# Packed constants and long DMA rows at the start, moved buffers in the mixer, and another split of PSUM: a two-layer hybrid diffusion trunk on eight cores

## The diff under test

- Small constants are packed on the host into five tensors (`pack0` to `pack3` through SyncE, `packb` through GpSimd), one DMA each; `xT` is laid out so that a DMA brings four tiles of 512 in rows of 8 KB. `o_gv` and `o_sv` are written as 4 KB rows in place of rows of 512 bytes.
- `cs0` (rotary tables) and `kout0`, `vout0` (outputs of keys and values) change places, so the waits on these outputs go from `qs` to the first `n`. The second copy of the rotary tables goes to weight slot 3, loaded by GpSimd when mLSTM begins; the wait on the outputs of windowed attention goes from the first `hu` to the first `hF`.
- In global attention the scores have three banks and are made three units ahead; mLSTM and the rest have three. From windowed attention on, the split is as before (two and four).
- In mLSTM's later half the sum of both directions and the gated norm are done with four fused VectorE operations of 64 columns each, and the squares move to GpSimd.

```diff
-        d["xT"] = inp("xT", [D, T])
-        d["cvec"] = inp("cvec", [128, 8])
+        d["xT"] = inp("xT", [2, 128, 4096])
+        d["pack0"] = inp("pack0", [128, 208])
+        d["pack1"] = inp("pack1", [128, 908])
+        d["pack2"] = inp("pack2", [33, 1664])
+        d["pack3"] = inp("pack3", [128, 1268])
+        d["packb"] = inp("packb", [128, 1296])
...
     def sp_program(self):
-        xv = d["xT"].rearrange("(k p) t -> p k t", p=128)
-        SP.dma(self.cvec[:], d["cvec"]).then_inc(*self.landed("sp_cvec", 0))
-        SP.dma(self.gvec[:], d["gvec"]).then_inc(*self.landed("sp_gvec", 0))
-        for l in range(NL):
-            SP.dma(self.badaT[:, l, :], d["b_adaT"][l]).then_inc(*self.landed("sp_bada%d" % l, 0))
-        f = self.f
-        for nm, src, rows in (("feats", "featsT", 33), ("fw1", "fw1", 33), ("fvec", "fvec", 128), ("fw2", "fw2", 128), ("fw3", "fw3", 128), ("fb3", "fb3", 1), ("hwin", "hwin", 128)):
-            SP.dma(f[nm][0:rows, :], d[src]).then_inc(*self.landed("sp_filt", nm))
+        SP.dma(self.pack0[:], d["pack0"]).then_inc(*self.landed("sp_pack0", 0))
+        SP.dma(self.f["pack2"][0:33, :], d["pack2"]).then_inc(*self.landed("sp_pack2", 0))
+        SP.dma(self.f["pack1"][:, :], d["pack1"]).then_inc(*self.landed("sp_pack1", 0))
         for c in range(2):
             if c:
                 self.after(SP, ("slot3_in", ("mod", (0, 3))))
-            for k in range(0, 8, 2):
-                SP.dma(self.xT[:, k:k + 2, CH(c)], xv[:, k:k + 2, CH(c)]).then_inc(*self.landed("sp_xy%d" % (c * 4 + k // 2), "x"))
-        for nm in ("lp", "cflags", "tri", "ropeP", "ssel", "m0rep", "m0c"):
-            SP.dma(d["s_" + nm][:], d[nm]).then_inc(*self.landed("sp_const", nm))
-        SP.dma(self.ident_f[:], d["ident"]).then_inc(*self.landed("sp_const", "ident"))
+            for hf in range(2):
+                SP.dma(self.xT[:, c, hf * 4:hf * 4 + 4, :], R4(d["xT"][c, :, hf * 2048:hf * 2048 + 2048])).then_inc(*self.landed("sp_xy%d" % (c * 4 + hf), "x"))
+        SP.dma(self.pack3[:], d["pack3"]).then_inc(*self.landed("sp_pack3", 0))
...
     def pe_filters(self):
-        self.after(PE, ("sp_filt", "hwin"), ("pool_init", 0))
+        self.after(PE, ("sp_pack2", 0), ("sp_pack1", 0), ("pool_init", 0))
...
-        at(8192, (a, "cs0", [128, 2, T], F32))
+        at(8192, (a, "kout0", [128, T], F32), (a, "vout0", [128, 8, 128], F32))
         at(8192, (m, "hf", [128, 8, 256], F32))
-        at(qs0, (a, "kout0", [128, T], F32), (a, "vout0", [128, 8, 128], F32))
+        at(qs0, (a, "cs0", [128, 2, T], F32))
-        at(m0, (a, "cs1", [128, 2, T], F32))
+        a["cs1"] = self.slots[3].bitcast(F32).rearrange("p (a b) -> p a b", a=2)
...
     def mixer_steps(self, l):
-        out += [("s", 0, 0), ("s", 1, 0)]
+        out += [("s", 0, 0), ("s", 1, 0), ("s", 2, 0)]
         for n in range(len(U)):
-            if n + 2 < len(U):
-                if n + 2 == 80:
-                    out += ml + late
-                    ml, late = [], []
+            if n == 77:
+                out += ml + late
+                ml, late = [], []
+            if n < 77:
+                out.append(("s", n + 3, 0))
+            elif n >= 78 and n + 2 < len(U):
                 out.append(("s", n + 2, 0))
...
     def pe_mix(self, l):
+            if n < local_s:
+                return self.ring("ml3", (0, 1, 2), *freed)
             return self.ring("ml", self.ML, *freed)
...
-                pb = B["s", l, x] = self.ring("score", (4, 5), ("act_p", (l, x)))
+                pb = B["s", l, x] = self.ring("score%d" % g, ((3, 4, 5), (4, 5))[g], ("act_p", (l, x)))
...
     def act_mix(self, l):
                 if i == 1 and x == 0:
-                    self.after(ACT, ("dve_pre", (l, 11)), ("sp_out_k", (l, 1)), ("sp_out_v", (l, 1)))
+                    self.after(ACT, ("dve_pre", (l, 11)))
...
+                if x == 0:
+                    self.after(ACT, ("sp_out_k", (l, 1)), ("sp_out_v", (l, 1)))
                 ACT.wait_ge(*self.upto("pe_F", (l, x, 0)))
...
     def dve_mix(self, l):
                 if n % 8 == 0:
-                    self.after(DVE, ("sp_out_k", (l, 0)), ("sp_out_v", (l, 0)), ("act_kf", (l, 0, 1)))
+                    self.after(DVE, ("pool_t1", (l, 5)))
...
                 if i:
-                    DVE.wait_ge(*self.upto("dve_hn0", (l, x, i - 1)))
+                    DVE.wait_ge(*self.upto("dve_hn", (l, x, i - 1)))
+                else:
+                    self.after(DVE, ("sp_out_k", (l, 0)), ("sp_out_v", (l, 0)), ("act_kf", (l, 0, 1)))
...
-                    DVE.tt(tmp, nv[:, :, 0:64], rb, ALU.mult).then_inc(*self.done("dve_hn", (l, x, i)))
-                    self.alias["dve_hn0", (l, x, i)] = ("dve_hn", (l, x, i))
-                    self.after(DVE, ("dve_hn", (l, x, i)), ("dve_hn", (l, 1 - x, 7 - i)))
-                    DVE.tt(hv, hv, tmp, ALU.add).then_inc(*self.done("dve_hn1", (l, x, i)))
+                    DVE.wait_ge(*self.upto("dve_hn", (l, 1 - x, 7 - i)))
+                    for hh in range(4):
+                        y = DVE.stt(hv[:, hh, :], nv[:, hh, 0:64], rd[:, hh:hh + 1], hv[:, hh, :], ALU.mult, ALU.add)
+                    y.then_inc(*self.done("dve_hn", (l, x, i)))
...
     def pool_mix(self, l):
+            elif kind == "w" and i == 0:
+                if x == 0:
+                    self.load(("cs", l), d["ropeCS"], (3,), f32=True)
...
+                POOL.tt(m["sq1"][:, x, :], m["hf"][:, t, :], m["hf"][:, t, :], ALU.mult).then_inc(*self.done("pool_sq", (l, i, x)))
...
     def sp_mix(self, l):
-            SP.dma((d["o_gv"] if g == 0 else d["o_sv"])[l].rearrange("(t p) n -> p t n", p=128), a["vout%d" % g]).then_inc(*self.landed("sp_out_v", (l, g)))
+            SP.dma((d["o_gv"] if g == 0 else d["o_sv"])[l].rearrange("p (t n) -> p t n", t=8), a["vout%d" % g]).then_inc(*self.landed("sp_out_v", (l, g)))
...
-        self.after(SP, *self.ml_end(l))
-        SP.dma(a["cs1"], d["ropeCS"]).then_inc(*self.landed("sp_cs", (l, 1)))
```

More of the change, by code:

```diff
@@ L236, in declare @@
             d[nm] = inp(nm, shp)
[L237 to L244, removed]
+        for nm, shp in (("ropeCS", [128, 2 * T]), ("gmQ", [64, 2, T]), ("gmK", [64, 1280]), ("dftF", [3, 128, 4096]), ("dftG", [4, 128, 3072]),
+                        ("C0", [NL, 2, 128, 2, 65]), ("ckT", [NL, 2, 128, 256]), ("cv", [NL, 2, 128, 2, 2, 65])):
             d[nm] = inp(nm, shp)
-        for nm, shp in (("yT", [D, T]), ("o_gk", [NL, 128, T]), ("o_gv", [NL, T, 128]), ("o_sk", [NL, 128, T]),
-                        ("o_sv", [NL, T, 128]), ("o_C", [NL, 2, 4, 128, 2, 65]), ("o_m", [NL, 2, 4, 4])):
+        for nm, shp in (("yT", [D, T]), ("o_gk", [NL, 128, T]), ("o_gv", [NL, 128, T]), ("o_sk", [NL, 128, T]),
+                        ("o_sv", [NL, 128, T]), ("o_C", [NL, 2, 4, 128, 2, 65]), ("o_m", [NL, 2, 4, 4])):
             d[nm] = outp(nm, shp)
@@ L268, in declare @@
         self.rstd = sb("rstd", [128, 2, 512])
[L269 to L274, removed]
+        self.pack3, self.packb = sb("pack3", [128, 1268]), sb("packb", [128, 1296], BF16)
+        p3 = self.pack3
+        d["s_lp"] = p3[:, 0:608].rearrange("p (a b) -> p a b", a=NL)
+        d["s_cflags"], d["s_tri"], d["s_ropeP"] = p3[:, 608:612], p3[:, 612:868].rearrange("p (a b) -> p a b", a=2), p3[:, 868:996]
+        self.ident_f, d["s_m0rep"] = p3[:, 996:1124], p3[:, 1124:1132].rearrange("p (a b c) -> p a b c", a=NL, b=2)
+        d["s_ssel"], d["s_m0c"] = p3[:, 1132:1266], p3[:, 1266:1268]
+        self.ident_bf, self.blockones = self.packb[:, 0:128], self.packb[:, 128:256]
+        self.mc, self.smask = self.packb[:, 256:1040], self.packb[:, 1040:1296]
         self.ones_f = sb("ones_f", [128, 128])
@@ L292, in declare @@
         f = {}
-        for nm, shp, dt in (("z1", [128, T], F32), ("z2", [128, T], F32), ("rr", [128, T], F32), ("ii", [128, T], I32), ("feats", [128, T], F32),
-                            ("fw3", [128, 512], F32), ("fw1", [128, 128], F32), ("fw2", [128, 128], F32), ("fb3", [128, 512], F32),
-                            ("hwin", [128, 264], F32), ("fvec", [128, 4], F32), ("fs", [128, 4], F32)):
+        for nm, shp, dt in (("z1", [128, T], F32), ("z2", [128, T], F32), ("rr", [128, T], F32), ("ii", [128, T], I32), ("pack2", [128, 1664], F32),
+                            ("pack1", [128, 908], F32), ("fs", [128, 4], F32)):
             f[nm] = self.carve(shp, dt)
@@ L355, in ps2, with load @@
         return self.psum[:, b:b + 2, :].rearrange("p a b -> p (a b)")
-    def load(self, key, src, where=None):
+    def load(self, key, src, where=None, f32=False):
         i = min(where or range(len(self.slots)), key=lambda x: self.slot_turn.get(x, -1))
@@ L441, in x_in @@
         if tag == (0, 0):
-            return "sp_xy%d" % (c * 4 + k // 2), "x"
+            return "sp_xy%d" % (c * 4 + k // 4), "x"
         l, s = tag
@@ L452, in act_sq @@
         self.ACT.wait_ge(*self.upto(*self.x_in(tag, k, c)))
```

(101 more changed lines are left out.)

68 lines of the change are left out of this document (26 added, 42 removed), and 2 rows, old and new, of the table CHAIN.

## The computation

```python
def trunk_layer(x, mod, p, mixer):
    h = rmsnorm(x, p['g_ff1']) * (1 + part(1)) + part(0)
    x = x + 0.5 * part(2) * swiglu(h, p['w1_gate'], p['w1_up'], p['w1_down'])
    h = rmsnorm(x, p['g_mix']) * (1 + part(4)) + part(3)
    y, ctx_state = mixer(h)
    x = x + part(5) * y
    h = rmsnorm(x, p['g_ff2']) * (1 + part(7)) + part(6)
    return x + 0.5 * part(8) * swiglu(h, p['w2_gate'], p['w2_up'], p['w2_down']), ctx_state

def mix_context(h, p):
    aq, ak, av, ao, ai, af, bq, bk, bv, cq, ck, cv, du = split_in(h @ p['w_in'])
    ya, st_f, st_b = mlstm_bidir(aq, ak, av, ao, ai, af, zero, zero, p)     # two directions, 4 heads
    yb = attend_blocks(rmsnorm(bq), rmsnorm(bk), bv, None)                  # global attention
    yc = attend_blocks(cq, ck, cv, _sink(p['sinks']))                       # windowed for latents
    yd = hyena_mixer(du, p)                                                 # FFT long convolution
    return jnp.concatenate([ya, yb, yc, yd], -1) @ p['w_out'], (st_f, st_b, keys, values)

# mLSTM, per chunk and direction
s = (q @ k.T) * exp(dmat - mt)
num, den = s @ v + w_inter * (q @ C), sum(s) + w_inter * (q @ n)
hc = num / max(|den|, exp(-mt))
C, n = decay * C + (wk * k).T @ v, decay * n + sum(wk * k)
# after both directions
hs = h_f + rev(h_b);  hs = hs * rsqrt(mean(hs * hs) + EPS);  y = hs * g_mlstm * sigmoid(o)
```

## Baseline

| what | before |
|---|---|
| three timed runs, us | 1803.46, 1855.77, 2047.77 |
| the profiled execution's own time, us | 1804.73 |
| its span, slowest core (6), us | 1803.7 |
| spans of all cores, us | 1790.2 to 1803.7 |
| granted TensorE clock, mean of a core | 0.942 to 0.950 |
| PE busy | 1542.9 us, 86% |
| DVE, ACT, POOL busy | 35%, 33%, 10% |
| chain that ended last | PE 76%, DVE 6%, DMA 6%, ACT 6%, issue 5% |
| DMA | 160.74 MB, mean 89 GB/s |

### Profiler output for the unedited kernel

One profiled execution on the slowest core, in us unless ns is written; L12 is line 12 of the kernel. 1 busy time (PEld: TensorE's weight loads), 2 busy tenths in 40 slices (PEclk: granted clock), 3 DMA queues, 4 the chain that ended last, 5 costly groups with the idle time before them and its releaser, 6 DMA issues.

```text
span 1803.7 us, 26600 instructions; the slowest of 8 cores (1790.2 to 1803.7 us)
## 1 busy us (share of the span) xinstructions
PE 1542.9 (86%) x9496; PEld 765.3 (42%) x9496; DVE 624.7 (35%) x1290; ACT 592.2 (33%) x1077; POOL 173.4 (10%) x266
## 2 busy tenths in 40 slices
PE   0879999994666889999999999999566579999997
PEld 0234444452443444444444444445343344444443
DVE  0332121334575644221114121134566354511113
ACT  0251111353554443311115111155564343511114
POOL 1000000213011101000000000022111101000000
PEclk9999999997788999999999999999687799999999
DMA  9855842615222456996167774240202415952022
GB/s 155 187 94 94 144 77 49 119 21 99 57 55 49 97 94 120 171 166 126 29 105 146 132 141 82 46 95 1 59 10 49 94 36 102 176 94 49 1 49 94
DMA packets 38778, 160.74 MB, mean 89 GB/s; under 512 B 5423, under 2 KB 14040, under 8 KB 25338
## 3 DMA queue, kind: packets, MB, share of 16 engines
q0 software_dynamic: 23808, 139.61, 44.5%
q1 hardware_dynamic: 14842, 19.42, 3.6%
HBM read 289.16 MB, written 9.45 MB: 166 GB/s over the span
## 4 chain that ended last, share of the span: by engine, by line
PE 76%; DVE 6%; DMA 6%; ACT 6%; issue 5%; SPq 0%; DVEq 0%; ACTq 0%; POOL 0%; POOLq 0%
PE ps L71 76%; ACT sb_arena L77 3%; DMA sb_arena<-hwin 2%; DMA o_gv<-sb_arena 2%; DVE sb_arena L80 2%; DVE sb_Clo L90 1%; DVE sb_arena L90 1%; DMA o_sv<-sb_arena 1%; ACT sb_hT L77 1%; ACT sb_rstd L77 1%; DMA sb_arena<-ropeCS 1%; ACT sb_sqb L77 1%; DVE sb_arena L93 0%; ACT sb_f32s L77 0%; ACT L77 0%
## 5 line engine op out<-in xcount | busy, mean ns | idle before, releaser
L71 PE MATMUL ps<-sb_hT,sb_slot 128*128 128x512 bf16 x2432 | 545.7, 383 | 20.7 <-ACT sb_hT L77 14.2
L71 PE MATMUL ps<-sb_arena 128*128 128x512 bf16 (+5 forms) x2424 | 403.8, 312 | 128.0 <-ACT sb_arena L77 76.5
L77 ACT ACTIVATE sb_arena<-ps 128x512 bf16<-128x512 f32 (+6 forms) x556 | 289.2, 545 | 582.9 <-PE ps L71 579.6
L71 PEld LDWEIGHTS ps<-sb_hT,sb_slot 128*128 128x128 bf16 x2432 | 235.6, 99 | 304.1 <-issue 38.1
L71 PEld LDWEIGHTS ps<-sb_arena 128*128 128x128 bf16 (+1 forms) x2424 | 201.0, 104 | 329.1 <-issue 178.4
L80 DVE TENSOR_TENSOR sb_arena<-sb_arena,ps 128x512 bf16<-128x512 f32 (+1 forms) x208 | 126.1, 606 | 475.2 <-PE ps L71 469.9
L71 PE MATMUL ps<-sb_hT,sb_arena 128*128 128x512 bf16 x1088 | 237.1, 379 | 0.0
L77 ACT ACTIVATE sb_sqb<-sb_xT 128x512 bf16<-128x512 f32 x112 | 68.8, 625 | 330.5 <-DVE sb_xT L90 306.7
L90 DVE SCALAR_TENSOR_TENSOR sb_xT<-ps,sb_Gcoef,sb_xT 128x512 f32<-128x512 f32 x96 | 72.1, 751 | 277.2 <-PE ps L71 277.2
L71 PEld LDWEIGHTS ps<-sb_hT,sb_arena 128*128 128x128 bf16 x1088 | 105.6, 98 | 126.1 <-issue 0.3
L71 PE MATMUL ps<-sb_arena,sb_slot 128*128 128x512 bf16 x608 | 138.6, 379 | 3.8 <-DVE sb_arena L80 3.8
(11 more groups left out here) (113 smaller groups left out, 892.5 us busy)
## 6 DMA issues: line engine op xcount, KB each, us to landing
sb_slot<-w_gu POOLq DMA_DIRECT2D x27, 1024.0 KB, 15.6
sb_slot<-w_ada POOLq DMA_DIRECT2D x25, 1024.0 KB, 11.4
sb_arena<-w_gu POOLq DMA_DIRECT2D x17, 1024.0 KB, 19.1
sb_arena<-w_down POOLq DMA_DIRECT2D x24, 704.0 KB, 7.3
sb_arena<-w_ada POOLq DMA_DIRECT2D x11, 1024.0 KB, 13.6
sb_slot<-w_in POOLq DMA_DIRECT2D x10, 1024.0 KB, 16.6
sb_slot<-dftF POOLq DMA_DIRECT2D x6, 1024.0 KB, 15.7
sb_slot<-dftG POOLq DMA_DIRECT2D x8, 768.0 KB, 7.5
```

The costliest lines, as they stand in the source:

```text
L71: return BLANK if self.e is None else self.e.matmul(out, lhsT=lhsT, rhs=rhs, start=start, stop=stop)
L77: return BLANK if self.e is None else self.e.activation(out=out, in_=in_, func=func, bias=bias, scale=scale)
```

## A guess before measuring

TensorE was taken to bound the kernel in both FFNs, leaving gains only at the start and in the mixers: 28 + 32 + 4 + 15 + 8 = 87 us off 1804, 1717; with a little given back 1720, 8 in 10 between 1685 and 1765.

## Timing with the edit

Faster: a run takes 5.4% less time than it did.

The changed kernel took 1706.55 us (median of four runs; the lowest is 1705.45), where before the lowest was 1803.46 us and the profiled execution 1804.73. The ratio is 0.9457, 95% interval 0.9429 to 0.9484: 5.4% faster, 98 us. A few executions of either kernel had one die at a lower clock; they are left out of the ratio. The forecast was 1720 us with a range of 1685 to 1765.

What follows compares the result with a forecast made beforehand.

Steps and rivals of the forecast that it cites:

- The start: Before the filters: packed small constants land at about 17 us, filters start 31 us earlier, 28 us kept.
- The discount of 3 us: At the start: most, not all, of the filters' 31 us earlier start is kept, namely 28 us.
- The outputs in front of mLSTM: In the mixers: a wait some 15 us later and longer rows take 23 us off layer 0, 9 off layer 1.
- Windowed attention: Layer 1: the windowed values' output, 18.9 us, now bounds only a much later step, 15 us off; rotary table 4 us.
- The table's term: In the mixers: the second rotary table, 10.4 us, comes early, but TensorE still had attention to do there: 4 us.
- mLSTM beside attention: Where mLSTM and global attention alternate: third score bank and fewer VectorE operations help, one mLSTM bank less hurts: 8 us, both layers.
- 3 us were set aside: Whole kernel: a little given back, so 1720 us is predicted in place of 1717.

## Afterwards

### Why the prediction was right, and where its terms were off

The main cause of the 98 us is that DMA waits were taken off TensorE's path at three places: the start (32.5 us), the outputs in front of mLSTM (31.7 us in both layers) and the windowed values' output in layer 1 (about 12 of the 14.3 us between mLSTM's end and the spectrum). A new split of PSUM between attention and mLSTM adds 11 us. The start is the largest: the filters' first matmul went from 48.2 to 15.3 us. With the packed constants loaded in eleven pieces again, and nothing else changed, the kernel took 1740.0 us against 1706.6, and that matmul stood at 47.3 us.

*The start.* The forecast was that eleven small DMAs wait their turn against the weight loads, that packed ones land at about 17 us, and that 28 of 31 us are kept. They landed at 15.0 us, and 32.5 us were kept up to the first mixer. The mechanism was right. The discount of 3 us was not needed: GpSimd's wait for the input ended at 63.1 us before and at 58.7 us after, just when the filters ended (58.65 us). The Trainium skill, page "DMA: Bandwidth & Descriptors", section on queues, rings and completion order, says that each DMA engine goes round the queues that have work, one packet at a time. By that rule a queue with many small pieces next to one with large ones is slow for its bytes, and the traces agree in the outcome: the same constants took until 47 us in pieces and until 15 us in three DMAs, at a DMA share of 0.94 and 0.95 over the first 60 us. The turns themselves are not shown by a run here.

*The outputs in front of mLSTM.* 23 and 9 us were forecast, 23.4 and 8.3 were saved. The reason was stated as one, a later wait and longer rows, and it is two that work together. With the waits put back and the long rows kept, layer 0 lost 9.5 us and layer 1 7.9; with the short rows put back and the waits kept late, layer 0 lost 6.2 and layer 1 nothing. In layer 1 the wait's place is nearly all of it: the output took 12.1 us before, and 11.6 in long rows with the waits put back. In layer 0, where more of the mixer's weights are moved at the same time, it took 27.0 and 13.1.

*Windowed attention.* 15 us were forecast for the wait on its values' output in layer 1, and 4 for the rotary table in both layers, 19 in all; the stretch from mLSTM's last transposes to Hyena's spectrum shows 5.4 and 14.3 us less, 19.7 in all. The sum is close by luck. About 2 us in each layer are 21 matmuls that the new order does before the transposes and not behind them. With the old wait on the outputs put back layer 1 lost 6.6 us, and by the traces the output itself took 18.9 us before and 13.5 with long rows and the old wait; the 5.5 us between them have no run of their own, but with the 6.6 and the 2 they come to about the 14.3. So the wait and the rows together are worth about 12 us, where 15 were forecast for the wait. The table's term was not borne out. With a copy of the table loaded late again, layer 1 lost nothing and layer 0 about 1 us on core 7 and less than 0.5 on cores 1, 2 and 5. The 5.4 us of layer 0 belong to the slowest core of the kernel before, where the table took 10.4 us against 4.8 to 7.2 on the others; that stretch took 82.2 to 82.3 us on cores 0, 5 and 7 before, 86.7 on cores 1 and 3, and 81.5 to 81.7 after. What held cores 1 and 3 stays open.

*mLSTM beside attention.* The term was too small, and its reason was only in part right. It said that a third score bank and VectorE's savings help, that a bank less for mLSTM hurts, and took 8 us. The stretches gained 6.6 and 5.3 us, 11.9, although each had about 21 matmuls more to do; with the old split of PSUM put back they lost 5.9 and 5.1 again, 11.0, and the kernel took 1720.3 us. TensorE works in order, and each score tile needs an exponential of about 0.6 us on ScalarE before its values' matmul may go. In layer 1 it waited 36.0 us for ScalarE with scores made two units ahead, and 9.2 with three. What it waits for now is VectorE: 22.2 us against 0.9. How much of that is the bank that mLSTM lost, and how much is VectorE's own work coming to light, no run tells, as banks and units ahead were put back together. One stop stayed in all three kernels: in layer 0 TensorE stands 7.9 us ahead of mLSTM's last transposes before and 6.1 after, and with the old split 5.2 us for ScalarE and 0.5 for VectorE just ahead of them. The rest of the change here, the fused operations, the squares on GpSimd, the products of mLSTM's keys made one step earlier and the new order, had no run of its own. It is what lets the old split do 20 matmuls more than the kernel before in 0.7 and 0.2 us less. The fused operations alone had little to give: four of 64 columns take 0.86 us, the two of 256 columns that they replace took 0.42 and 0.43 and some 0.1 us between them.

*The sum.* 3 us were set aside for a loss given back later. Nothing was given back. The forecast's 13 us too many are, roundly, 4.5 at the start, 4 in mLSTM's stretches, 3.6 in the spectrum's and about 3 set aside, less 1 us by which the slowest core's last stretch was longer. The 3.6 us are not the change's doing: on the slowest core before, the two spectrum stretches took 39.3 and 39.5 us at a granted clock of 0.96, on five other cores of the same execution the first took 37.6, and after both took 37.65.

### What to carry to other kernels

Small constants that the first matmul needs should come in a few DMAs with long rows when large loads run on another queue: their number sets when they land, not their bytes. When a step waits for an output to leave a buffer, two things can be done, move the wait to a later user of the memory and make the output's rows longer, and it takes a look at each occurrence to see which one counts. Where an in-order engine alternates between two producers, try the next PSUM bank, and one more unit ahead, with the one whose partner's latency ends the waits; read that from who waits for whom, and read it again after the change, as the bound moves to the other side. When stages are compared by marks, count the instructions between the marks: a new order can carry work across one.

### What the runs showed of the hardware

- An output of 512 KB took 24.5 to 27.2 us from issue to landing in rows of 512 bytes on the eight cores of the kernel before in layer 0, beside weight loads of 1 MB each, and 11.1 to 13.0 in rows of 4 KB in the kernel after. In layer 1, with fewer of those loads, the kernel before had 11.4 to 14.1 us, the kernel after 10.5 to 13.7, and the kernel after with the short rows put back 12.8 to 16.5. On one core of the run with the old waits the long rows took only 7.1 us in layer 0: the landing under load differs from core to core by several microseconds.
- The spectrum's 229 matmuls took 39.3 us at a granted clock of 0.96 and 37.65 us at 1.00, with TensorE busy 35.1 and 33.4 us; other engines were as busy in both. Both kinds stand side by side in one execution: before, core 6 had 39.3 us and cores 0, 1, 3, 5 and 7 had 37.6. With the old waits put back it was 39.3 us on cores 3 and 5 and 37.6 or 37.7 on cores 1, 2, 4 and 7. So a difference of 1.6 us in such a stretch, read on one core, says nothing of a change.
- With the PSUM split of before the stretches' granted clock was 0.80 and 0.82, against 0.83 and 0.82 after. In layer 0 TensorE was busy 2.4 us longer for the same work (858 and 860 matmuls), so of the 5.9 us there some are clock; in layer 1 the 5.1 us are waits.
